# A hybrid encoder layer on one core: one term of the attention scores as two 64-row matmuls in two row groups

## What was changed

The scores against the keys' upper parts stay two 128-row matmuls. Against the keys' lower parts only the queries' upper parts are multiplied: columns 0 to 511 by a 64-row matmul in partitions 0 to 63, columns 512 to 1023 by a 64-row matmul in partitions 64 to 127, whose queries come from the new tile `qs_up`. The product of the two lower parts is left out. `qs_up` is filled by two transfers a head on the sync queue, and takes the place of two strips of `w_out`; those two are now loaded with the last two, behind the last scores.

```diff
-        sb(s_c, "strips_out", [P, 6 * D])
+        sb(s_c, "strips_out", [P, 4 * D])
+        qs_up = sb(s_c, "qs_up", [P, 2, SEQ], F32R)
...
-            for k in range(6):
+            for k in range(4):
                 out_strip(k)
+
+            def queries_up(h, half):
+
+                sp.wait_ge(S["misc_free"], MISC[("q", h, half)] + 1)
+                if h >= 2:
+                    sp.wait_ge(S["score_done"], NT * (h - 1))
+                cols = slice(half * 512, (half + 1) * 512)
+                sp.dma_start(qs_up[HD:P, h % 2, cols].bitcast(F32), qs[0:HD, h % 2, cols].bitcast(F32)).then_inc(S[f"q_up{half}"], 16)
...
+            queries_up(0, 0)
+            queries_up(0, 1)
             for h in range(NSEQ * NH):
                 if h:
                     block_out(2 * h - 1)
+                if h + 1 < NSEQ * NH:
+                    queries_up(h + 1, 0)
+                    queries_up(h + 1, 1)
...
-            for k in range(6, KT):
+            sp.wait_ge(S["score_done"], NSTEP)
+            for k in range(4, KT):
                 out_strip(k)
...
                 if u % 4 == 0:
                     pe.wait_ge(S["misc_free"], MISC[("q", h, u // 4)] + 1)
+                    pe.wait_ge(S[f"q_up{u // 4}"], 16 * (h + 1))
                 b = 2 * (s % 2)
-                for a in range(2):
-                    for c in range(2):
-                        last = mm(ps[:, b + c, :], qs[:, h % 2, u * P:(u + 1) * P],
-                                  keys[:, h // NH, h % NH // GROUP, a, c * 512:(c + 1) * 512], a == 0, a == 1)
+                k = keys[:, h // NH, h % NH // GROUP]
+                for c in range(2):
+                    mm(ps[:, b + c, :], qs[:, h % 2, u * P:(u + 1) * P], k[:, 0, c * 512:(c + 1) * 512], True, False)
+                for c, (rows, q) in enumerate(((slice(0, HD), qs), (slice(HD, P), qs_up))):
+                    last = mm(ps[:, b + c, :], q[rows, h % 2, u * P:(u + 1) * P],
+                              k[rows, 1, c * 512:(c + 1) * 512], False, True)
                 last.then_inc(S["score_done"], 1)
```

More of the change, by code:

```diff
@@ L400, in encoder_layer @@
             "x2_hi", "x2_split", "x2_free", "fb_in", "xb_in0", "xb_in1", "sq_done0", "fx_done",
-            "pads_set", "u_st0", "u_st1", "q_st0", "q_st1")}
+            "pads_set", "u_st0", "u_st1", "q_st0", "q_st1", "q_up0", "q_up1")}
         later = {**{f"op_in{i}": (f"strip_in{i}", 32) for i in range(NP)}, "fhi_out0": ("strip_in7", 32),
```

## What the kernel has to compute

```python
def encoder_layer(x, p, ...):
    h = rms_norm(x, ln_mix_pre)
    z = h @ w_in                      # columns: pool group | q | k | v
    pool_out = pool_mixer(u, pool_w, pool_scale)
    q = apply_rope(rms_norm(q, q_norm), cos, sin)
    k = apply_rope(rms_norm(k, k_norm), cos, sin)
    attn_out = block_attention(q, k, v)
    mix = concatenate([pool_out, attn_out]) @ w_out
    x = x + rms_norm(mix, ln_mix_post)
    ...                               # gated feed-forward, then the per-layer input

def one_block(qblk):                  # 128 queries against 1024 keys
    s = einsum('bqkgd,bskd->bkgqs', qblk, k) * scale
    p = softmax(s, axis=-1)
    return einsum('bkgqs,bskd->bqkgd', p, v)
```

## The kernel as it stood

| what | value |
|---|---|
| measured time, median of 3 | 2371.58 us |
| span of the profiled execution, from first to last instruction | 2371.2 us |
| granted TensorE clock, mean | 0.993 |
| score matmuls: first and last start | 253.3 and 636.8 us |
| 253.7 to 637.0 us (383.3 us): busy PE, VectorE, ScalarE | 371.08, 335.65, 317.93 us |
| same stretch: busy GpSimd; share of the DMA engines | 192.54 us; 0.29 |
| strips of `w_out`, issue to landing, median (253 to 640 us) | 7.1 us |

### Profiler output for the unedited kernel

One profiled execution on the slowest core, in us unless ns is written; L12 is line 12 of the kernel. 1 busy time (PEld: TensorE's weight loads), 2 busy tenths in 40 slices (PEclk: granted clock), 3 DMA queues, 4 the chain that ended last, 5 costly groups with the idle time before them and its releaser, 6 DMA issues.

```text
span 2371.2 us, 29645 instructions
## 1 busy us (share of the span) xinstructions
PE 2305.7 (97%) x10928; PEld 1907.5 (80%) x10928; DVE 1684.8 (71%) x1754; ACT 1038.1 (44%) x1539; POOL 951.7 (40%) x557
## 2 busy tenths in 40 slices
PE   8999999999999989999999999899999999999999
PEld 7888787877778868888887888788788888877877
DVE  5766788888755687676766555888889965575852
ACT  4433788888744453333333222444343333233221
POOL 0000345555423655444443566344456534550210
PEclk9999999999999999999999999999999999999999
DMA  5222233232268884453547867564457587676432
GB/s 198 72 73 97 87 59 74 61 54 59 49 159 246 246 252 161 138 173 122 171 141 262 305 254 263 163 219 163 155 199 260 196 325 265 249 244 236 147 120 75
DMA packets 333550, 402.75 MB, mean 170 GB/s; under 512 B 32736, under 2 KB 236512, under 8 KB 333280
## 3 DMA queue, kind: packets, MB, share of 16 engines
q1 hardware_dynamic: 333408, 400.87, 51.9%
HBM read 259.18 MB, written 137.43 MB: 167 GB/s over the span
## 4 chain that ended last, share of the span: by engine, by line
PE 80%; DVE 8%; DMA 5%; issue 3%; ACT 2%; POOL 1%; SPq 1%; POOLq 0%; DVEq 0%; ACTq 0%
PE ps L1424 46%; PE ps L1213 29%; PE ps L1216 5%; DMA row_scales<-recip 2%; DVE ring L2179 1%; DVE reg L2187 1%; DMA scales<-row_scales 1%; DMA xb<-x_turned 1%; DVE negmax L2083 1%; DMA f_turned<-ev 1%; DVE atb L2097 0%; DVE pt L2125 0%; DVE fhi L2299 0%; DMA ff_forms<-fhi 0%; ACT pt L1529 0%
## 5 line engine op out<-in xcount | busy, mean ns | idle before, releaser
L1424 PE MATMUL ps<-reg,ring 128*128 128x512 f32 x5544 | 1271.0, 391 | 27.0 <-DVE ring L2179 17.7
L1424 PEld LDWEIGHTS ps<-reg,ring 128*128 128x128 f32 x5544 | 1045.5, 189 | 251.2 <-DVE ring L2179 22.0
L1529 ACT ACTIVATE ring<-wraw 128x1024 fp32r<-128x1024 f32 (+2 forms) x152 | 143.7, 946 | 389.5 <-PE ps L1424 389.5
L2179 DVE TENSOR_TENSOR ring<-wraw,ring 128x1024 fp32r<-128x1024 f32 (+2 forms) x152 | 232.2, 1528 | 63.4 <-ACT ring L1529 62.6
L1213 PE MATMUL ps<-win,ht 128*128 128x512 f32 (+1 forms) x1152 | 228.2, 359 | 8.5 <-DVE win L2053 8.3
L1213 PEld LDWEIGHTS ps<-win,ht 128*128 128x128 f32 x1152 | 191.1, 191 | 39.3 <-DVE ht L2010 7.3
L1529 ACT ACTIVATE ring<-ws 128x1024 fp32r<-128x1024 f32 (+2 forms) x114 | 108.0, 947 | 253.3 <-PE ps L1424 236.3
L2179 DVE TENSOR_TENSOR ring<-ws,ring 128x1024 fp32r<-128x1024 f32 (+2 forms) x114 | 175.0, 1535 | 43.2 <-ACT ring L1529 42.6
L2125 DVE TENSOR_TENSOR pt<-ps,pt 128x512 fp32r<-128x512 f32 x256 | 173.6, 685 | 40.5 <-ACT pt L1529 37.6
L1213 PE MATMUL ps<-wout,ct 128*128 128x512 f32 x768 | 180.6, 393 | 2.0 <-DVE wout L2106 1.7
L1529 ACT ACTIVATE pt<-ps 128x512 fp32r<-128x512 f32 x256 | 153.3, 600 | 56.7 <-PE ps L1216 55.9
(11 more groups left out here) (205 smaller groups left out, 2921.4 us busy)
## 6 DMA issues: line engine op xcount, KB each, us to landing
reg<-ff_forms SPq DMA_DIRECT2D x42, 1536.0 KB, 10.0
ff_forms<-fhi SPq DMA_DIRECT2D x88, 512.0 KB, 3.2
wraw<-in_w_gate SPq DMA_DIRECT2D x88, 256.0 KB, 4.2
wraw<-in_w_up SPq DMA_DIRECT2D x88, 256.0 KB, 4.7
ff_forms<-ev SPq DMA_DIRECT2D x44, 512.0 KB, 2.9
wraw<-in_w_down SPq DMA_DIRECT2D x48, 384.0 KB, 5.4
reg<-ff_forms SPq DMA_DIRECT2D x14, 1024.0 KB, 6.8
xt_a<-in_xt SPq DMA_DIRECT2D x16, 512.0 KB, 4.5
```

The costliest lines, as they stand in the source:

```text
L1424: last = nc.tensor.matmul(ps[:, 2 * chain + m, :], ring[:, st % 3, a, m, k * P:(k + 1) * P], reg[:, k, i, e, :], start=OPENS[i] and k == 0 ...
L1529: copy = lambda out, src, **k: nc.scalar.activation(out, src, ACT.Copy, **k)
L2179: V.tensor_tensor(ring_block(u, st, 1), weight_source(u, i), f(ring_block(u, st, 0)), ALU.subtract).then_inc(S["w_split"], 1)
```

## Timing with the edit

Change in run time: +2.0%.

The kernel after the change took 2421.31 us (median of 4 runs, 2415.04 to 2423.44), beside 2372.74 us for the kernel before in the same comparison. The ratio is 1.0198, with a 95% interval from 1.0173 to 1.0223: slower, by 47 us of 2373. The loss is far outside the noise; whether it is more than 2% is not settled, since the interval goes to both sides of that.

A forecast was written before the change was run, and what follows sets the result against it. TensorE was taken to set attention's pace only just, with the sync queue nearly as full and bounding it after the change. Sum: 2371.6 - 4 (attention) + 6 (start) + 3 (end) = 2377 us, range 2359 to 2392.

The forecast's parts named there:

- The queue inside attention: Attention: two more issues a head use up sync queue's slack; stage stays near 24 us a head, gain about 4.
- The pair: Score matmuls in attention: full overlap of two 64-row matmuls saves 0.23 us a step, ceiling 29 us; no overlap saves nothing.
- The way to 2356 us: Attention: pairs overlap, round trips have hidden slack, 0.2 us a step survives; 25 us less 9; chance of faster 0.27.
- The start: Start of attention: first copy stands behind four strips and lands near 260 us, delaying first scores by about 6 us.
- The end: After the last scores: four late strips rather than two, two issues and 1 MB more, cost about 3 us.

## Looking back

### Why the prediction was wrong

The forecast was 2377 us, slower by 5; the kernel took 2421 us, slower by 47 to 49. The range, which ended at 2392, was too low. The direction was right, but in part by luck: the largest loss came from attention, the stage that was forecast to gain. The main cause of the measured loss is that the copies of the queries stand on the sync queue behind work that is finished only late in each head: TensorE waited for them 22.4 us in 14 of the later heads. With the same copies issued by ScalarE right behind the eviction that makes them, those waits were gone and the kernel took 2397.2 us instead of 2421.3.

- **The queue inside attention: the step that failed.** The prediction took the sync queue for a matter of pace: nearly full, with a slack of about 0.9 us a head that two more issues of about 0.5 us use up, hence a stage at 24 us a head as before, and a gain of 4 us. The reading behind it was wrong. The slack counted only the wait for new reciprocals, 31.4 us; the same view of the kernel before has 294.9 us of waits in some 387, 176.2 of them for `ot`. The 12.0 us that it took for a round trip and its issues hold five issues of 2.5 us together, and otherwise mostly such waiting: they show the stage's pace and not one that the queue sets. The queue had time; what it lacked was an early place for the copies. The prediction said that TensorE would now wait for the copies, and gave that wait no price. What counted was the latency from the last thing ahead of a copy to its first reader: in every head the queue waits for the eviction of `ot`, then stores, reads scales back, and only then issues the copies. In one head of the trace after the change, the queries to be copied were ready at 561.32 us and their copy was issued at 570.60; it landed 2.8 us later and TensorE had stood for 2.15 us. The stage grew by 35.3 us where a gain of 4 was forecast. With the four full matmuls put back and the copies kept, the stage still grew by 25.8 us (260.9 to 670.2).
- **The pair: both cases of the prediction missed it.** It said that full overlap of the two 64-row matmuls saves 0.23 us a step, and that no overlap saves nothing. The matmuls do overlap, since with both in one row group (both in partitions 0 to 63) a step was 0.24 us longer, and still nothing is saved. Going from 128-row to 64-row weights and back costs 0.37 us, by the trace in weight loads that no longer run under matmuls; a second pair right behind the first added only 0.22 us. A step without waits went from 2.72 to 2.86 us. With only the four score matmuls changed, and neither copies nor moved strips, the stage was 8.3 us longer in the trace and the kernel 0.13% slower (-0.03 to 0.30), which is not told apart from no change. The way to 2356 us, which needed 0.2 us a step and lay below the prediction's own range, was therefore not there.
- **The start: near.** Forecast were about 6 us, the first scores near 260; they came at 261.5, 8.2 us later than before, behind a wait of 7.2 us. The forecast put it down to the copy's place behind four strips. Issued by ScalarE, on another queue, the first copy still took 7.2 us to land beside those strips, and TensorE waited 6.0.
- **The end: mis-sized.** Forecast were about 3 us; the output projection took 9.2 us longer. The last of the four strips landed 17.3 us after its issue, and TensorE stood for 9.5 us. With the strips moved alone the last landed after 8.9 us, and the projection took 4.7 us longer. Why a strip takes 17 us in the kernels that also copy queries was not settled.

The Trainium skill, "TensorE: Matmul & The Clock Gate", section "Packing small matmuls — row/col tiling", says that matmuls in different row groups run at the same time. The traces agree: a second pair added 0.22 us to a step, not 0.46. The same section says that a weight load overlaps matmuls in flight only when its row group differs. The 64-row load behind 128-row matmuls agrees, with 0.37 us idle before it. The 128-row loads of the kernel before don't fit that rule alone: they run under 128-row matmuls, and four score matmuls take 0.92 us. The section also names a load into a background buffer of weights as one that is pulled ahead, which no run here shows by itself.

Sum of what the traces show for the change: 8.2 us at the start, 35.3 in attention, 0.1 up to the projection, 9.2 in it, and 2.6 given back later. Of the 35.3, 23.8 went when ScalarE issued the copies: 16.0 of TensorE's idle time and 7.8 of its busy time, with the mean granted clock at 0.99 instead of 0.97. That the 7.8 us are the lower clock behind long waits fits both, but was not tested alone. The other 11.5 us stayed; the 8.3 of the pair alone are most of them.

### What to carry to other kernels

A transfer that feeds the critical engine is priced from the last thing ahead of it in its queue to its first reader, and not by its issue time against the queue's slack; put it where its producer finishes. Whether a queue is full is read from all of its waits, not from one of them. A pair of half-height matmuls in two row groups costs one matmul, but going to half height and back has a price of its own, 0.37 us in this kernel: here one pair a step lost, and a second pair between the same crossings cost one matmul for two. If buffers are taken from a prefetch to make room, the prefetch's new landing is part of the price.

### What was unexpected of the hardware

- Two 64-row matmuls in two row groups overlapped fully (0.22 us for a further pair), while the change to half height and back took 0.37 us that a step of full-height matmuls does not show.
- A wait of some 2 us inside attention was followed by a granted clock of 0.61 over 4.4 us, and a step of 4.4 us in place of 2.9. Another of 2.4 us was not followed by a lower clock.
- Strips of 0.5 MB issued within 2 us of one another landed 5.5 to 17.3 us after their issue, the last one far behind the others.
